# A hybrid Mamba-2 / sparse-attention / PEER decoder step on one core: the prompt's four tiles pass its stages as three groups instead of two

## The diff under test

Group a is tile 0 (128 tokens), group b tiles 1 and 2 (256), group c tiles 3 and the sample (192); every group streams the mixer's weights, so they are read three times. The expert order is laid out anew: all of tile 0's `peer_u` gathers, 16 empty places, all of its `peer_v` gathers, then tile 1's, and so on. Group b owns 272 places, group c 384, the late stages 356 (before: 448 in group b, 548 in the late stages). With less room, the weights of group b have three places instead of four. Tile 2 alone has its experts ranked between the gathers (tiles 1 and 3 before). The cached pages of the sample are still averaged inside group a's attention, two steps to a hook instead of one. The rest of the diff fits buffers, indices and asserts to groups of one tile and to the third group.

```diff
--- before.py
+++ after.py
...
@@ -1584,9 +1590,11 @@
             sp.dma_start(row[:], k.norm_ffn_w.partition_broadcast(P)[:, 0, :]).then_inc(row_in, 16)
             k.w.feed(sp)
             if g.first:
-                for i, t in enumerate((2, 3)):
-                    sp.dma_start(k.x_ahead[i], k.x_prompt[0, P * t:P * t + P, :]).then_inc(k.ahead_in[i], 16)
-                sp.dma_start(k.x_ahead[2][0:NS, :], k.x_sample.rearrange("b s d -> (b s) d")).then_inc(k.ahead_in[2], 16)
+                for t in (1, 2):
+                    sp.dma_start(k.x_ahead[t - 1], k.x_prompt[0, P * t:P * t + P, :]).then_inc(k.ahead_in[t - 1], 16)
+            elif not g.sample:
+                sp.dma_start(k.x_ahead[2], k.x_prompt[0, P * 3:P * 3 + P, :]).then_inc(k.ahead_in[2], 16)
+                sp.dma_start(k.x_ahead[3][0:NS, :], k.x_sample.rearrange("b s d -> (b s) d")).then_inc(k.ahead_in[3], 16)
             for i, t in enumerate(g.prompt):
                 sp.wait_ge(added, i + 1)
                 sp.dma_start(k.x1_dram[P * t:P * t + P], x[:, i]).then_inc(x_out, 16)
...
@@ -1727,9 +1736,11 @@
             sp.dma_start(skT[:], k.keys_turned).then_inc(sk_in, 16)
             for i in range(HC):
                 k.w.feed(sp, i // 2 + k.w.slots)
-                store(i)
-            for i in range(NS_BUF):
-                sp.wait_ge(s_out[i], 16 * (HC // NS_BUF))
+                if TP == 2:
+                    store(i)
+            if TP == 2:
+                for i in range(NS_BUF):
+                    sp.wait_ge(s_out[i], 16 * (HC // NS_BUF))
 
         @block.gpsimd
         def _(pool):
...
@@ -3110,12 +3122,14 @@
 
     NR = 14
     FILL = 16
-    indexed = [0, 2, S]
+    PAUSE = 16
+    indexed = [0, 1, 3, S]
 
     def __init__(self, nc, k, ctx, looped):
         self.nc, self.k, self.looped = nc, k, looped
-        before = [k.share[n] for n in ("norm", "conv", "ssd", "zgate", "bs", "kv", "qk", "cmp_prompt")]
-        self.spread = sum(before), sum(before) + k.share["attn_prompt"]
+        before = sum(k.shares["b"].values()) + sum(
+            k.shares["c"][n] for n in ("norm", "conv", "ssd", "zgate", "bs", "kv", "qk", "cmp_prompt"))
+        self.spread = before, before + k.shares["c"]["attn_prompt"]
         sb = lambda n, s, d=F32: ctx.enter_context(nc.sbuf_tensor("e_" + n, s, d))
         sem = lambda n: ctx.enter_context(nc.semaphore("e_" + n))
         self.ring = sb("ring", [P, self.NR, D])
...
@@ -3166,16 +3180,14 @@
                 u(tu, i, i + 4)
                 v(tv, c + i - a, c + i - a + 4)
 
-        LAG, LATE = 28, 64
+        LAG = 28
         u(0, 0, P)
-        u(1, 0, LAG)
-        both(1, LAG, P, 0, 0)
-        v(0, P - LAG, P)
-        v(1, 0, P - LATE)
+        order.extend([("none", 0)] * self.PAUSE)
+        v(0, 0, P)
+        u(1, 0, P)
         u(2, 0, LAG)
-        both(2, LAG, min(P, LAG + LATE), 1, P - LATE)
-        u(2, min(P, LAG + LATE), P)
-        v(1, P - max(0, LAG + LATE - P), P)
+        both(2, LAG, P, 1, 0)
+        v(1, P - LAG, P)
         u(3, 0, LAG)
         both(3, LAG, P, 2, 0)
         v(2, P - LAG, P)
...
@@ -3183,7 +3195,9 @@
         u(S, 0, NS)
         v(3, P - LAG, P)
         v(S, 0, NS)
-        assert len(order) == 2 * T
+        self.real = [p for p, (kind, n) in enumerate(order) if kind != "none"]
+        self.seq = {p: i for i, p in enumerate(self.real)}
+        assert len(self.real) == 2 * T
         self.order = order
         self.u_at = {n: p for p, (kind, n) in enumerate(order) if kind == "u"}
         self.v_at = {n: p for p, (kind, n) in enumerate(order) if kind == "v"}
...
@@ -3294,11 +3312,13 @@
 
     def gather_until(self, passed):
 
-        while self.gathered < min(2 * T, max(self.limit(), self.ahead)):
-            before = self.gathered - self.NR
-            if before >= 0 and self.freed(before) >= passed:
+        while self.gathered < 2 * T and self.real[self.gathered] < max(self.limit(), self.ahead):
+            place, before = self.real[self.gathered], self.gathered - self.NR
+            if before >= 0 and self.freed(self.real[before]) >= passed:
                 break
-            self.gather(self.gathered)
+            if place == self.v_at[0] and passed <= self.u_at[P - 1] + 5:
+                break
+            self.gather(place)
             self.gathered += 1
 
     def gather(self, place):
...
@@ -3627,13 +3647,14 @@
     def __init__(self, nc, k, ctx):
         self.k = k
         self.sems = {g: [ctx.enter_context(nc.semaphore(f"w{g}_in{i}")) for i in range(n)]
-                     for g, n in (("a", 5), ("b", 4))}
+                     for g, n in (("a", 5), ("b", 3), ("c", 4))}
 
     def start(self, g):
         k = self.k
         ring = k.ex.ring[:].rearrange("p r n -> p (r n)")
         self.places = [k.wb[:, i, :] for i in range(2)]
-        self.places += [ring[:, 2 * D * i:2 * D * i + 2 * D] for i in range(3)] if g.first else [k.h[:], k.xs[:]]
+        self.places += [ring[:, 2 * D * i:2 * D * i + 2 * D] for i in range(3)] if g.first else [k.h[:], k.xs[:]] if g.sample else [
+            k.xs[:]]
         self.slots, self.sem = len(self.places), self.sems[g.name]
         self.pieces = []
         self.list_pieces()
...
@@ -3647,7 +3668,7 @@
         parts = [1 + CONV_DIM // 256, D_INNER // 256, KD // 2 * 3 + 4 + HPK // 2 + 1, KD // 2 * 2 + KD // 2 + PH]
         assert sum(parts) == len(self.pieces)
         self.part = [part for part, n in enumerate(parts) for _ in range(n)]
-        free = [[0, 1], [0, 1, 2], [0, 1, 2, 3], [0, 1, 2, 3]]
+        free = [[0, 1], [0, 1, 2], [0, 1, 2, 3], [0, 1, 2, 3]] if g.sample else [[0, 1]] + [[0, 1, 2]] * 3
         opens = {2: [0, 1, 1, 3], 3: [0, 1, 2, 3]}
         last, total = [-1] * self.slots, [0] * self.slots
         self.slot, self.before, self.counts, self.opens = [], [], [], []
...
@@ -3710,12 +3731,12 @@
 def build(nc, k):
     with ExitStack() as ctx:
         allocate(nc, k, ctx)
-        first, second = Group("a", [0, 1]), Group("b", [2, 3, 4])
-        shares = {"a": dict.fromkeys(k.share, 0), "b": k.share}
+        groups = Group("a", [0]), Group("b", [1, 2]), Group("c", [3, 4])
+        late_share = k.share
         with ExitStack() as kept:
             allocate_kept(nc, k, kept)
-            for g in (first, second):
-                k.share = shares[g.name]
+            for g in groups:
+                k.share = k.shares[g.name]
                 k.w.start(g)
                 with ExitStack() as work:
                     allocate_group(nc, k, work, g)
...
@@ -3741,7 +3762,8 @@
                     clear_semaphores(nc)
                     stage_query(nc, k, g)
                     clear_semaphores(nc)
-                k.ex.let(2 if g.first else S)
+                k.ex.let(g.prompt[-1] + 1)
+            k.share = late_share
         with ExitStack() as late:
             k.room = [k.wb[:].rearrange("p a n -> p (a n)"), late.enter_context(nc.sbuf_tensor("room", [P, 4 * D], F32))[:]]
             with ExitStack() as one:
...
@@ -3792,9 +3814,12 @@
     k.dt, k.da, k.nacum, k.eacum, k.to_end, k.cdec = (
         sb(n, [P, TILES, HEADS]) for n in ("dt", "da", "nacum", "eacum", "to_end", "cdec"))
     k.tail_dec = sb("tail_dec", [P, 16, NB])
-    k.share = dict(norm=2, conv=46, ssd=16, zgate=56, bs=46, kv=22, qk=30, cmp_prompt=18, attn_prompt=108, ba=42, out=24, query=38,
-                   state=112, mix=46, sbs=34, cmp=24, attn=194, sba=30, sample_out=32, sample_query=76)
-    k.ex = Experts(nc, k, ctx, [1, 3])
+    parts = ("norm", "conv", "ssd", "zgate", "bs", "kv", "qk", "cmp_prompt", "attn_prompt", "ba", "out", "query")
+    k.shares = {"a": dict.fromkeys(parts, 0),
+                "b": dict(zip(parts, (2, 36, 26, 40, 40, 10, 14, 6, 54, 20, 12, 12))),
+                "c": dict(zip(parts, (2, 45, 34, 33, 34, 20, 22, 18, 99, 24, 14, 39)))}
+    k.share = dict(state=73, mix=30, sbs=22, cmp=16, attn=126, sba=20, sample_out=20, sample_query=49)
+    k.ex = Experts(nc, k, ctx, [2])
     k.wb = sb("wb", [P, 2, 2 * D])
     k.w = Weights(nc, k, ctx)
     k.top = sb("top", [P, 2, TOPK])
...
```

More of the change, by code:

```diff
@@ L122, in stage_norm @@
         NT = len(g.tiles)
-        x = [sb(f"x{i}", [P, D]) for i in range(NT)] if g.first else k.x_ahead
-        junk = sb("junk", [P, D]) if g.first else k.zs[:, D:]
+        x = [sb(f"x{i}", [P, D]) for i in range(NT)] if g.first else [k.x_ahead[t - 1] for t in g.tiles]
+        junk = sb("junk", [P, D]) if g.first else (k.xs if g.sample else k.zs)[:, D:]
         ss, mean, root, rstd = (sb(n, [P, NT]) for n in ("ss", "mean", "root", "rstd"))
-        x_in = [sem(f"x_in{i}") for i in range(NT)] if g.first else k.ahead_in
+        x_in = [sem(f"x_in{i}") for i in range(NT)] if g.first else [k.ahead_in[t - 1] for t in g.tiles]
         squared, averaged, rooted, scaled, turned, evacuated, dve_own = (
@@ L889, in _ @@
                 if f == 0:
-                    pe.wait_ge(*ssd["y_done"])
+                    if ssd["y_done"][1]:
```

(72 more changed lines are left out.)

## What the kernel has to compute

```python
def _block(x, ...):                       # prompt: x is (1, 512, 1024); sample: (8, 8, 1024)
    h = _rmsnorm(x, norm_mix_w)
    z, xbc, dt_raw, q, kv_c, kv_s, kv_w, nsa_g, br_g = _split_proj(h @ w_in)
    y_ssm, conv_new, ssm_new = _mamba_branch(z, xbc, dt_raw, ...)     # conv over 4 tokens, chunks of 128, state carried on
    o_attn, win_new = nsa_core(q, kv_c, kv_s, kv_w, gates)            # causal: a tile reads the keys of the tiles before it
    g = jax.nn.sigmoid(br_g)
    merged = g[..., :D_MODEL] * (y_ssm @ w_ssm_branch) + g[..., D_MODEL:] * (o_attn @ w_attn_branch)
    x = x + merged @ w_out
    return x + _peer_tokens(_rmsnorm(x, norm_ffn_w), ...)

def _peer(h, peer_wq, peer_sub_keys, peer_u, peer_v):
    q = (h @ peer_wq).reshape(n, PEER_HEADS, 2, PEER_HALF)            # 8 heads
    s = jnp.einsum('nhcd,hckd->nhck', q, peer_sub_keys)
    ...                                                                # top 16 of 128^2 experts for each head and token
    act = jax.nn.gelu(jnp.einsum('nd,nhkd->nhk', h, peer_u[experts])) # 128 rows of 1024 float32 per token, from peer_u
    return jnp.einsum('nhk,nhkd->nd', g * act, peer_v[experts])       # and 128 rows from peer_v
```

## The kernel as it stood

| | before |
|---|---|
| time, median of 3 | 2868.01 us (2854.39 to 2870.92) |
| the profiled execution | 2863.3 us, span 2861.6 us |
| DMA, whole span | 843.31 MB, 295 GB/s |
| of it, queue of the gathers | 644.95 MB |
| first `peer_u` gather begins | 643.2 us |
| first `peer_v` gather begins | 1110.2 us |
| last gather begins | 2839.4 us |
| TensorE, VectorE, ScalarE, GpSimd busy | 73%, 52%, 21%, 52% |

### Profiler output for the unedited kernel

The page is one execution under the profiler, slowest core; times in us unless marked ns, Lnnn a source line. Parts: engine busy times, 40 slices in busy tenths (PEclk is TensorE's granted clock), DMA queues, the critical chain, the costliest instruction groups (busy, mean ns, idle before and its releaser), DMA issues. The chain is left out here.

```text
span 2861.6 us, 31474 instructions
## 1 busy us (share of the span) xinstructions
PE 2075.8 (73%) x10991; PEld 1322.6 (46%) x10991; DVE 1496.8 (52%) x3579; ACT 613.0 (21%) x1798; POOL 1486.2 (52%) x1509
## 2 busy tenths in 40 slices
PE   8999988985967879967789856754267776645044
PEld 6788863764646557643355533322144442111010
DVE  4421024046898985337731369778675665106810
ACT  4331037011533220005520112321011110000000
POOL 1210000015445576647654578767756776557775
PEclk9999989987987989988999977876578997878567
DMA  5224353445773899989989979989989999999998
GB/s 188 89 74 147 126 199 121 154 144 168 275 241 107 286 359 412 350 343 362 342 318 379 369 250 355 412 320 361 398 301 402 408 409 365 384 393 409 347 409 316
DMA packets 209779, 843.31 MB, mean 295 GB/s; under 512 B 25752, under 2 KB 32728, under 8 KB 190104
## 3 DMA queue, kind: packets, MB, share of 16 engines
q0 software_dynamic: 170912, 644.95, 59.8%
q1 hardware_dynamic: 38712, 196.36, 18.6%
HBM read 821.80 MB, written 23.54 MB: 295 GB/s over the span
## 5 line engine op out<-in xcount | busy, mean ns | idle before, releaser
L3322 POOL DMA_INDIRECT e_ring<-in_peer_u,e_idx x576 | 660.1, 1146 | 397.7 <-DVE e_dot L3478 214.4
L3322 POOL DMA_INDIRECT e_ring<-in_peer_v,e_idxT x576 | 610.6, 1060 | 316.3 <-issue 154.7
L3478 DVE CUSTOM_DVE_ANT_0 e_ring<-e_ring,e_h 128x1024 f32<-128x1024 f32 x576 | 708.5, 1265 | 114.7 <-DMA e_ring<-in_peer_u,e_idx 48.9
L3389 PE MATMUL ps<-e_ring,e_wz 128*32 128x512 f32 x2304 | 357.4, 749 | 346.0 <-DMA e_ring<-in_peer_v,e_idxT 342.3
L3389 PEld LDWEIGHTS ps<-e_ring,e_wz 128*32 128x32 f32 x2304 | 75.5, 125 | 548.0 <-issue 539.1
L362 PE MATMUL ps<-hTb,wb 128*128 128x320 f32 x384 | 113.0, 451 | 0.0
L1685 POOL CAST ra_atf<-ra_at 128x32 f32<-128x32 uint32 x8 | 1.7, 211 | 174.1 <-DVE ra_hit L1678 174.1
L362 PEld LDWEIGHTS ps<-hTb,wb 128*128 128x128 f32 x384 | 74.6, 199 | 30.0 <-issue 4.6
L3521 DVE TENSOR_TENSOR e_x<-e_x,ps 128x512 f32<-128x512 f32 x10 | 6.4, 684 | 153.1 <-PE ps L3389 153.1
L1084 POOL MEMSET inda<- 128x256 f32 x1 | 0.3, 312 | 150.7 <-POOLq L3771 150.7
L641 POOL TENSOR_TENSOR sa_xdt<-xnata,dt 128x512 f32<-128x512 f32 x8 | 8.3, 1042 | 114.1 <-ACT mTa L504 97.0
(11 more groups left out here) (728 smaller groups left out, 4299.7 us busy)
## 6 DMA issues: line engine op xcount, KB each, us to landing
wb<-in_weights SPq DMA_DIRECT2D x63, 1024.0 KB, 5.9
e_ring<-in_weights SPq DMA_DIRECT2D x36, 1024.0 KB, 4.9
wb<-in_late_weights SPq DMA_DIRECT2D x6, 2048.0 KB, 10.8
room<-in_late_weights SPq DMA_DIRECT2D x6, 2048.0 KB, 15.3
h<-in_weights SPq DMA_DIRECT2D x11, 1024.0 KB, 7.9
xs<-in_weights SPq DMA_DIRECT2D x10, 1024.0 KB, 7.9
e_ring<-in_peer_u,e_idx POOLq DMA_INDIRECT x576, 7.2
e_ring<-in_peer_v,e_idxT POOLq DMA_INDIRECT x576, 8.7
```

Source lines behind the costliest of these rows:

```text
L3322: nc.gpsimd.indirect_dma_start(out=self.ring[:, self.slot(place), :], out_offset=None, in_=k.peer_u if kind == "u" else k.peer_v, in_offse ...
L3389: last = nc.tensor.matmul(k.ps[32 * b:32 * b + 32, self.SUMS + i, :], self.wz[:, at:at + 32], self.ring[:, self.slot(self.v_at[n]), 512 * ...
L3478: v.tensor_tensor_reduce(uu, uu, self.h[:, tile % 2, :], 1.0, 0.0, ALU.mult, ALU.add, self.dot[:, tile % 2, t:t + 1]).then_inc(self.dotted, 1)
```

## Measured

The edit cost 4.3% of the run time.

The changed kernel takes 2986.23 us (median of 9 runs, 2975.42 to 2989.74) against 2861.57 us for the kernel before, timed beside it (median of 10). The ratio is 1.043, 95% interval 1.0408 to 1.0452: the change makes the kernel 125 us slower, where 2800 us was forecast.

The account below looks back on a forecast made before the run. TensorE was taken to bound the kernel until the first gather at 643 us, then mostly the DMA engines; 455 us for group a, 700 for group b and 1645 for the remaining bytes gave 2800 us, range 2700 to 2895.

Parts of the forecast that it names:

- the last term of the sum: After groups a and b: the remaining 603 MB move at the 366 GB/s the kernel before reached after 1363 us, 1645 us.
- Afterwards the gathers fill the DMA engines: Kernel before, after the first gather at 643 us: gathers fill the DMA engines, up to 410 GB/s, lagging only at 700 to 1000 us.
- The third reading of the weights, put at 165 us: Where DMA engines bound: 60 more weight pieces, 63 MB, cost about 165 us at 380 GB/s.
- the forecast's total of 903: Whole changed kernel: 903 MB of traffic in all, of which 818 remain after group a's 85.
- Group a at 455 us: First group, now 128 columns: projections save little, attention, SSD and tile-wise parts about half; ends near 455 us instead of 640.
- the weight load takes 194 to 199 ns and then sets the pace: Group a's projections: 128-column matmuls would cost about 110 ns, but the weight load beside each takes 194 to 199 ns.
- Group b at 700 us: Second group, 256 tokens, at most 272 gathers, about 215 MB: TensorE's stage work and VectorE with 128 dot products hold it to 700 us.
- a win of 185 us: Gathers brought forward as group a ends earlier: the earlier start wins 185 us, most of it taken back by the third weight reading.
- The rival that the prediction named: Group b needs 790 us, late stages fall to their own chain of waits: 2900 us; no own chance, slower overall 0.19.

## Review

### Why the prediction was wrong

**The main cause, shown.** The stages alone, run as three groups, take about 140 us longer than as two, because parts of a pass do not shrink with its tokens. With all expert work taken out of both kernels, three groups take 2187 us and two take 2044, a difference of 143 us against the measured loss of 125 (one execution each; the ten of the full kernel before spread over 19 us). Half of it, 69 us, is the query stage: each group ranks one tile there, VectorE is busy 55 to 57 us with that whether the group has one prompt tile or two, and before the change only two of the prompt's tiles were ranked in a query stage (two others in between the gathers), now three. The rest is spread: 31 us over attention and its neighbours, 24 us in the convolution, 16 elsewhere. The 69 us are partly a move: the third ranking is no new work, it stood between the gathers before, where the kernels without expert work don't do it. How much it cost there was not measured.

**The step that failed, the last term of the sum: "What remains, 603 MB, goes at 366 GB/s: 1645 us".** The sum had a term for group a (455 us) and for group b (700 us), but none for group c's own pass through the stages; that group was counted only by its bytes. The bytes were right, about 607 MB from 1198 us on (277 in group c, 330 behind it). They went at 341 GB/s and took 1779 us, 134 more than the term. With group a 37 us shorter and group b 81 us longer than forecast, that is the whole way from 2800 us to the trace's 2977.5.

**"Afterwards the gathers fill the DMA engines", that is, the rest of the work goes at the rate of the bytes.** This premise failed, and with it the form of the whole sum. A DMA share of 0.9 to 1.0 was read as the bound. With gathers of a quarter of the bytes the kernel before moves 390 MB instead of 843 and still takes 2761 us, 103 less. Bytes are one limit among several on a path whose steps stand in a fixed order. VectorE's dot products with the gathered rows are another: over an eighth of the columns they give back 132 us before and 141 after. A third may be GpSimd, which issues a gather every 1.25 us at best; it was seen to run back to back, but no run took it away.

**The third reading of the weights, put at 165 us.** The bytes are as forecast, 63 MB (though the forecast's total of 903 should read 906, as 843 and 63 add up). Their price is not: taking 48 of them out of group c gave back 37 us, in the traces nearly all of it in that group. At that rate all 63 MB would be worth about 49 us, an estimate. Group c's greater cost is not in the bytes but in the pass that reads them.

**Group a at 455 us.** It was 417.5. The step "the weight load takes 194 to 199 ns and then sets the pace" failed: the trace of the changed kernel still records 192 ns for a weight load of group a's z gate, but that is no floor for the spacing of the products. The z-gate stage's 256 matmuls went from 65.4 to 34.0 us as their columns went from 256 to 128, 255 to 133 ns apiece (the stage's length over 256), so the products nearly halved, and the convolution of the group went from 100 to 62 us. The forecast was too long here, by 37 us.

**Group b at 700 us.** It took 781 us. Without expert work the same group takes 695 us, so the forecast amounted to expert work that costs nothing; its 272 places (steps in the fixed order of the gathers), of which 16 are empty, cost 86 us.

**What the earlier start was worth.** It was called a win of 185 us; the first gather did move up by 272 us, with group a's end. Yet the full kernels minus the ones without expert work leave 819 us of expert work visible before (2861.6 - 2042.5) and 792 us after (2977.5 - 2185.7): the earlier start bought 27 us at most, since the 819 hold the ranking of two tiles between the gathers and the 792 of one. Before, group b hid its places well, 448 for 204 us (0.45 us each). After, group b's 272 cost 0.31 each, but group c's 384 cost 299 us, 0.78 each, the same as the 0.79 of the part behind the groups and near the 0.87 of that part before. Group c is shorter by itself (530 us against 812 for group b before) and its places are heavier: 256 of its 384 are dot products, against 256 of 448, with the ranking of one tile among them in either. From 1300 to 1400 us VectorE is busy 96 us of 100 and TensorE 47, with 0.65 of its clock granted; work that is moved there is hardly hidden. Which of the two, the short group or the heavy places, weighs more was not tested. So the balance is +143 for the stages in three groups, -27 for all expert work, 116 in the two traces.

**The rival that the prediction named** ("790 us in group b, late stages on their own chain, 2900 us") was close: group b took 781 us, and the part behind the groups gave up 206 us for 192 places. What it lacked too is group c's own pass, and both it and the range (to 2895 us) ended below the result.

What stays open: how the 27 us divide between dot products, sums, gather issue and the ranking that left; and how much of the 69 us would return if one more tile were ranked beside the gathers again. Neither was tried.

### What to carry to other kernels

Before splitting work into more groups, price one more pass from the stages that do not scale with its size (ranking, norms, the turn from one stage to the next), by what they take in the narrowest group there is; the summed busy time of TensorE's products doesn't show it, here +36 us for +143. When a run leaves out a part of the work to price the rest, list what goes out with it: here rankings went too, one more on one side than on the other. A transfer share near 1 isn't yet a bound: see what issues the transfers and whether that engine runs back to back, and test by cutting bytes while keeping the instructions. Work that is available earlier is worth only what the stretch that receives it can hide.

### What the runs showed of the hardware

GpSimd's share in a gather does not depend on its bytes: where no dot product runs it is 0.94 to 0.95 us of issuing and 0.30 us before the next, with rows of 4 KB in the kernel before or of 1 KB in the same kernel with smaller gathers. The Trainium skill, "Perfetto Trace Analysis", section "DMA Instruction — SWDGE (GPSIMD)", says that the profiled interval of such a transfer ends when the last descriptor is generated and not when the data have moved; that agrees, as the `peer_u` gathers of the kernel before land 7.2 us after their issue (median).

It does depend on VectorE. With long dot products running back to back, many gathers took twice as long. In the kernel before, the first of these rows has no dot beside it, the others have:

```profile
2636.32 0.94 POOL L3322 DMA_INDIRECT e_ring<-in_peer_u,e_idx  x1 [0.30 <-issue]
...
2649.65 1.29 DVE L3478 CUSTOM_DVE_ANT_0 e_ring<-e_ring,e_h 128x1024 f32<-128x1024 f32 x1
2649.69 0.94 POOL L3322 DMA_INDIRECT e_ring<-in_peer_u,e_idx  x1 [0.30 <-issue]
...
2650.88 1.21 DVE L3478 CUSTOM_DVE_ANT_0 e_ring<-e_ring,e_h 128x1024 f32<-128x1024 f32 x1
2650.93 1.97 POOL L3322 DMA_INDIRECT e_ring<-in_peer_u,e_idx  x1 [0.31 <-issue]
```

Not every gather beside a dot is stretched: the one at 2649.69 took 0.94 us, and the dot 1.29 us where its neighbours took 1.21 to 1.22. Over the whole trace the 237 `peer_u` gathers with over 0.3 us of a dot beside them took 1.42 us in the mean, the 278 with none 0.95 us. And with the dots over 128 of 1024 columns in the changed kernel, the mean issue of a `peer_u` gather fell from 1161 to 952 ns (in the kernel before from 1146 to 956):

```profile
L3342 POOL DMA_INDIRECT e_ring<-in_peer_u,e_idx x576 | 548.4, 952 | 451.9 <-DVE e_dot L3498 235.0
...
L3498 DVE CUSTOM_DVE_ANT_0 e_ring<-e_ring,e_h 128x128 f32<-128x128 f32 x576 | 186.6, 352 | 252.0 <-DMA e_ring<-in_peer_u,e_idx 230.3
```

The Trainium skill, "GPSIMD Engine Reference", section "1. Specifications", lists GpSimd's SBUF interfaces as shared with VectorE, in contention with instructions that have two SBUF inputs; the dot product is such an instruction, and the trace agrees, with 1.42 us in the mean against 0.95. With quarter-size gathers and full-width dots the mean did not fall in the kernel before (1146 to 1201 ns), so it is the dots and not the bytes that stretch it.
